# Moving a third of a sparse tile's dot products behind the last one-hot job in a two-layer encoder kernel

**Profiler page.** How to read it: one execution, slowest core, us unless ns; L and a number is a source line. 1 busy time by engine, 2 the same in 40 slices (tenths; PEclk the granted TensorE clock), 3 DMA queues, 4 the chain that set the end, 5 groups by cost and what they waited for, 6 DMA issues and landing times. The chain is left out here.

```text
span 3689.4 us, 52493 instructions
## 1 busy us (share of the span) xinstructions
PE 3476.9 (94%) x17778; PEld 3039.5 (82%) x17778; DVE 2601.2 (71%) x5086; ACT 1414.0 (38%) x2400; POOL 1647.8 (45%) x1144
## 2 busy tenths in 40 slices
PE   7988989989999999999988889899999999999999
PEld 5566878989999988888864767789999999888887
DVE  7855341699999468888788544407999993788886
ACT  4255433434333333333332544333333333333332
POOL 3731514466766532222146325245666765322221
PEclk9999999999999999999989999999999999999999
DMA  4103313679898999999730033137798979999996
GB/s 148 29 24 115 105 49 104 211 276 311 326 330 296 302 363 362 352 357 350 256 110 21 24 126 103 52 103 254 261 331 300 343 280 302 387 352 356 353 350 234
DMA packets 337918, 858.46 MB, mean 233 GB/s; under 512 B 36896, under 2 KB 157088, under 8 KB 334240
## 3 DMA queue, kind: packets, MB, share of 16 engines
q1 hardware_dynamic: 227104, 536.89, 43.7%
q0 software_dynamic: 73728, 268.47, 19.0%
q10 hardware_dynamic: 36864, 50.35, 3.7%
HBM read 743.37 MB, written 112.20 MB: 232 GB/s over the span
## 5 line engine op out<-in xcount | busy, mean ns | idle before, releaser
L1884 POOL DMA_INDIRECT t_stages<-in_peer_v,t_idx x256 | 258.2, 1009 | 730.5 <-DVE pair L2095 715.4
L1871 POOL TENSOR_TENSOR t_ul<-t_u,t_uh 128x1024 fp32r<-128x1024 f32 x168 | 402.1, 2394 | 224.7 <-ACT t_uh L1788 224.0
L2130 PE MATMUL pair<-h_high,t_uh 128*128 128x384 f32 x1376 | 474.7, 345 | 17.9 <-PEq L119 12.1
L2165 PE MATMUL pair<-h_high,t_ah 128*128 128x512 f32 x1536 | 475.3, 391 | 9.9 <-DVE h_high L2084 9.9
L2165 PE MATMUL pair<-t_v_early,t_ah 128*128 128x512 f32 x1536 | 472.8, 389 | 0.0
L2130 PE MATMUL pair<-h_low,t_uh 128*128 128x384 f32 x1376 | 463.1, 337 | 0.0
L2130 PE MATMUL pair<-h_high,t_ul 128*128 128x384 f32 x1376 | 462.8, 336 | 0.0
L297 POOL TENSOR_TENSOR x_w_low<-x_w_raw,x_w_high 128x512 fp32r<-128x512 f32 x128 | 175.9, 1383 | 431.4 <-ACT x_w_high L290 231.9
L1798 ACT ACTIVATE t_act<-pair 128x384 f32<-128x384 f32 x256 | 125.8, 491 | 585.1 <-PE pair L2130 585.0
L2165 PEld LDWEIGHTS pair<-h_high,t_ah 128*128 128x128 f32 x1536 | 289.7, 189 | 70.9 <-issue 10.7
L2165 PEld LDWEIGHTS pair<-t_v_early,t_ah 128*128 128x128 f32 x1536 | 288.3, 188 | 59.7
(11 more groups left out here) (436 smaller groups left out, 8133.0 us busy)
## 6 DMA issues: line engine op xcount, KB each, us to landing
t_u<-in_peer_u SPq DMA_DIRECT2D x256, 512.0 KB, 8.4
t_stages<-in_peer_v SPq DMA_DIRECT2D x256, 512.0 KB, 5.4
acts<-t_act ACTq DMA_DIRECT2D x256, 192.0 KB
gates<-t_stages SPq DMA_DIRECT2D x96, 512.0 KB, 7.5
t_stages<-acts SPq DMA_DIRECT2D x256, 192.0 KB, 5.5
t_stages<-gates SPq DMA_DIRECT2D x32, 768.0 KB, 7.9
t_u<-gates SPq DMA_DIRECT2D x32, 768.0 KB, 7.3
p_w_raw<-in_peer_wq SPq DMA_DIRECT2D x64, 256.0 KB, 3.0
```

Of the source, the lines that this page charges most:

```text
L1871: e.tensor_tensor(ul[n % U_SLOTS], u[:, n % U_SLOTS, :, :], uh[n % U_SLOTS].bitcast(F32), ALU.subtract).then_inc(u_split, 1)
L1884: e.indirect_dma_start(value_slot[j % V_SLOTS], None, v_rows, bass.IndirectOffsetOnAxis(ap=idx[:, j:j + 1], axis=0)).then_inc(value_got[j ...
L2130: mm = e.matmul(out, a[n % U_SLOTS][:, q, :], b[:, 1:TT, q, :], start=(q == 0 and m == 0), stop=(q == KT - 1 and m == 2))
L2165: mm = e.matmul(k.bank[2 * t + half][:, :], l[:, s, (t - 1) * P:t * P], r[s][:, half * 512:(half + 1) * 512], start=(begins and m == 0), s ...
```

**Starting point.**

| What | Value |
|---|---|
| Median of 3 runs | 3702.85 us (3700.3 to 3708.14) |
| Profiled execution | 3691.16 us, its span 3689.4 us |
| Mean granted TensorE clock | 0.976 |
| TensorE (PE) busy | 3476.9 us, 94% |
| VectorE (DVE) busy | 2601.2 us, 71% |
| GpSimd (POOL) busy | 1647.8 us, 45% |
| ScalarE (ACT) busy | 1414.0 us, 38% |
| DMA | 858.46 MB, mean 233 GB/s |

**Computes.**

```python
def peer_ffn(h, w_query, sub_keys, u_tab, v_tab):
    q = (h @ w_query).reshape(B, L, PEER_HEADS, 2, PEER_HALF)
    s = jnp.einsum('blhtd,htnd->blhtn', q, sub_keys, preferred_element_type=F32)
    s1, i1 = lax.top_k(s[:, :, :, 0], PEER_TOPK)
    s2, i2 = lax.top_k(s[:, :, :, 1], PEER_TOPK)
    cand_s = (s1[..., :, None] + s2[..., None, :]).reshape(B, L, PEER_HEADS, PEER_TOPK * PEER_TOPK)
    top_s, pos = lax.top_k(cand_s, PEER_TOPK)
    gate = jax.nn.softmax(top_s, axis=-1)
    ...
        u = u_tab[i_blk]
        a = jax.nn.gelu(jnp.einsum('tkd,td->tk', u, h_blk, preferred_element_type=F32))
        return jnp.einsum('tk,tkd->td', (g_blk * a).astype(h.dtype), v_tab[i_blk])
```

**Patch.** Eight dots fewer stand in each of the three routings (10 instead of 18), and 24 follow behind the last `spread`. The plan of times starts at chunk 15 instead of 12, gives the late dots 0.3 chunks each, and the three one-hot blocks start at chunks 31, 63 and 95. The first six gathers stand two each behind the splits of chunks 14, 15 and 16. In the value phase the loads of chunks 4 to 7 come ahead of the wait for all activation stores, each with a wait for the one store that it reads.

```diff
-    START = {1: 30, 2: 63, 3: 96}
+    START = {1: 31, 2: 63, 3: 95}
...
-        ROUTE_DOTS = {0: 0, 1: 18, 2: 18, 3: 18}
+        ROUTE_DOTS = {0: 0, 1: 10, 2: 10, 3: 10}
+        LATE_DOTS = 24
         JOB_DOTS = {1: 24, 2: 24, 3: 26}
...
-            times, at = [], 12.0
+            times, at = [], 15.0
             for t in range(1, TT):
                 n = ROUTE_DOTS[t]
                 end = START[t] - 1.0
...
                 at = START[t] + JOBS / 2
+            times += [at + 0.3 * (x + 1) for x in range(LATE_DOTS)]
             return times
...
-            return 15 if j < R_SLOTS else math.ceil(times[j - R_SLOTS] + 1) + 2
+            return 14 + j // 2 if j < R_SLOTS else math.ceil(times[j - R_SLOTS] + 1) + 2
...
                 load_gates(0, 1)
+                for n in range(RING, BODY):
+                    e.wait_ge(a_stored[n % A_SLOTS], 16 * (n // A_SLOTS + 1))
+                    chunk(0, n, False)
                 for slot in range(A_SLOTS):
                     e.wait_ge(a_stored[slot], 16 * (NKEY // A_SLOTS))
                 e.wait_ge(stored[1], 16 * (PIECES - 1) * (TT - 1))
-                for n in range(RING, BODY):
-                    chunk(0, n, False)
...
                 for t in range(1, TT):
                     route(t)
                     spread(t)
+                dot(LATE_DOTS)
```

**Effect.** Run time went down by 0.98%.

The changed kernel takes 3667.07 us (median of 4 runs, 3659.79 to 3669.85) against 3701.57 us (4 runs, 3696.98 to 3708.14) on the same chip: the ratio is 0.9902, with a 95% interval of 0.9881 to 0.9923. The forecast of 3673 us and the sign hold. Its terms are each off by a few us, partly in opposite directions, and some of its reasons don't hold as they were written.

What follows compares the result with a forecast made beforehand. TensorE, busy 94% of the span, was taken as the bound, so only its waits and slow clock could be won. -32.6 - 12.1 - 12.7 + 28 = -29.4 us gave 3673 us, range 3648 to 3697 us.

Steps and rivals of the forecast that it cites:

- routing and first gathers: Expert stage: TensorE's waits for DVE's routing go (-32.6 us), and early waits for POOL's low parts go (-12.1 us).
- late dots and gathers: Chunks 111 to 120: 24 late gathers cost TensorE 14 us per layer, +28 us (bounds 13 and 46); late dots are covered.
- seam: Start of value phase: earlier activation loads remove 9.9 us of TensorE waits and two clock drops, -12.7 us.
- so 9.1 us of DVE work leave each: Routing: eight dot products fewer, at 1.14 us apart, shorten each routing by 9.1 us.
- the 4 us left standing: Routing: allowance of 4 us of waits kept for the four tight routings (bounds 0 and 16).
- rival (b): Routings stay late: long small operations make four tight routings each about 2.5 us late; 12 us given back, 3685 us; chance 0.14.
- upper bound of 22.9: Late gathers: loss per layer if DMA engines move 25.0 MB at 387 GB/s, including some three clock drops.
- Rival (a): Late gathers hide: only POOL's 6.4 us per layer lost, 3658 us, or nothing lost, 3645 us; chance 0.13.
- (c): Late stretch: DMA engines give only 343 GB/s with gate stores, 31.1 us lost per layer; no change, 3708 us; chance 0.07.
- (d): Late gathers go only at 3.4 us each, POOL waits for finished dots, 39 us lost per layer; slower, 3723 us; chance 0.06.
- Issued then and landing 5.5 us later, by 3158: Seam: value chunk 4's activation load, issued when the first value split ends at 3151.2 us, lands well before 3163.9.
- What would show it: Signs: no routing wait over 2.5 us, no seam or early low-part waits; late waits some 10 us per layer, DMA full.

Runs made afterwards that it cites:

- e11: Changed kernel with 14 dots per routing and 12 late instead of 10 and 24, on another chip than e6: 3643.51 us, ratio to before 0.9861.
- e6: Changed kernel with 14 dots per routing and 12 late instead of 10 and 24: 3639.19 us, ratio to before 0.9832.
- e10: The changed kernel again, unedited, on a second chip: 3659.85 us, ratio to before 0.9896.
- e3: Kernel before with only the first six gathers regrouped, two each behind the splits of chunks 14 to 16: 3694.76 us against 3699.05.
- e5: Changed kernel with 18 dots per routing as before and none late: 3685.3 us.
- e1: Changed kernel whose 24 late gathers per layer fetch 64 values per token instead of 1024, with as many gathers issued: 3650.57 us.
- e2: Changed kernel whose 24 late gathers per layer fetch 512 values per token instead of 1024: 3638.87 us.
- e4: Kernel before with only the seam edit: loads of value chunks 4 to 7 wait for one store each, ahead of the wait for all: 3681.01 us.

**Why the prediction was right, and where it was not.**

The terms can be set against stages, since e11 is the change nearly without late gathers' waits and with routings in time. Its expert stages sum to 1249.1 us (those of e6, the same kernel with one routing late, to 1254.1), before's to 1298.7, the changed kernel's to 1273.3, in e10 too:

| Term, both layers | forecast | measured | with the other profile |
|---|---|---|---|
| routing and first gathers | -44.7 | -49.6 (before to e11) | -44.6 (e6) |
| late dots and gathers | +28 | +24.2 (e11 to changed) | +19.2 (e6) |
| seam | -12.7 | -7.2 (value phases) | -10.8 (e10) |
| sum | -29.4 | -32.6 | -36.2 (e10) |

The signs and the order of the terms came out as forecast. That the sum lies within some 3 to 7 us is in part luck: routing and late gathers came out better than forecast and the seam worse.

*Routing.* The waits go, as forecast, but the lateness was reckoned from the dots alone ("so 9.1 us of DVE work leave each") and from one row wait of 2.0 us, and was mis-sized. A dot itself costs 1.05 us, near the 1.14; what was left out is that fewer dots also meant 3.6 us less of operations stretched by POOL's splits and 3.2 us less of waiting for rows, in the mean of six routings. A routing came out 15.2 us shorter, and its choice 6.6 to 6.8 us early instead of 0.2 to 1.8. The small operations of the earlier trace rows were read as scatter, and the 4 us left standing and rival (b) rest on that; the large part of the scatter has one cause, the splits, and it shrank. Without those 4 us the forecast's two terms make -48.7, against the -49.6 of e11. With the margin that came of it the edit moved more dots than it needed: e6 and e11 put four back into each routing at almost no wait. Routing 1 was said to have "some 13 us to spare" and has 6.6 and 6.8: TensorE, which loses its early waits, comes to the transposes sooner.

*First gathers.* The overrun of 1.8 us does hide in POOL's lead in the changed kernel. e3 shows that the regrouping alone would not have done it: it is worth 8.9 of the 12.1 us and leaves the second wait, and the rest comes with the later plan of times (e5), as the term's last step (gathers held until a dot is done) had it.

*Late dots and gathers.* 14 us per layer forecast, 12.1 measured. The choice between the bounds was near, with its reason: POOL's issues alone cost 4.5 us (e1; forecast 6.4) and the bytes another 7 (e1 and e2 to the change), less than the upper bound of 22.9. The engines gave 407 GB/s where 387 was assumed, but by the same working that lowers the bound only to 19.6 us; why the bytes cost less than that no run shows. Rival (a) is excluded, and (c) and (d) too: the waits came to 9.1 and 7.2 us per layer, above (a)'s limit of 6 and far below 25, and POOL's waits for finished dots, on which (d) rests, to 1.7 us. Rival (b) is excluded by the transposes, none of which waits. The Trainium skill's 358 GB/s for one core (DMA: Bandwidth & Descriptors, Specifications) does not hold for this mix either: both windows of 52 us lie above it.

*Seam.* The step that missed is "Issued then and landing 5.5 us later, by 3158". It misses even alone: in e4 the activations of chunks 4 and 5 of the second layer land in 9.3 and 12.1 us, the gates behind them in 9.1, at a DMA share of 1.03 and 403 GB/s from 3138.5 to 3178.5 us. TensorE loses only 0.3 and 0.4 us by that, so the term came to 11.8 of 12.7 us there in spite of the step.

```profile
t_stages<-acts SPq DMA_DIRECT2D x1, 192.0 KB, 12.1
...
t_stages<-gates SPq DMA_DIRECT2D x1, 768.0 KB, 9.1
```

The chain of waits of the changed kernel, then of e10, shows the same two loads, the activations of chunk 5 and the gates:

```profile
3132.68 12.30 DMA t_stages<-acts
...
3148.58 11.52 DMA t_stages<-gates
```

```profile
3125.26 12.16 DMA t_stages<-acts
...
3141.01 9.23 DMA t_stages<-gates
```

The activations take as long in all three; what is later in the changed kernel are the gates, and the wait comes back with them (DVE waits 3.11 us for them at 3160.19, TensorE 2.13 us at 3162.50). In e10 they land almost as early as in e4, and TensorE waits 0.4 us. So the same kernel falls short of the term by 5.5 us in one profile and by 1.9 in the other. The forecast took the landing times from the kernel before and did not ask what the loads find in the queues. That the late gathers delay the gates is likely, since e4 and e5, which have none, wait 0.4 us at most, but not shown: e1, with next to none of their bytes, waits 1.3 us in its first layer.

*What would show it.* No transposes wait, no early low part waits, late waits of some 10 us per layer in three to four pieces with the clock down behind the longer ones and DMA full: all seen. As to "no wait of the value phase at the seam": there were waits of 1.7 and 2.1 us, in e10 of 1.0 and 0.4.

What stays open: what decides how many operations a routing has stretched (two to five in e5, three and five in the same routing of e11 and e6). It would need the phase of POOL's splits against each routing's start, which no run set by hand.

**What to carry to other kernels.**

Price work that is taken out of a chain of small VectorE operations by what it does to their meetings with GpSimd and to the chain's waits for transfers too, not by its own duration alone: here these two were 6.8 of 15.2 us. When work is moved to a place where an engine is idle, ask of its transfers where the queues are full and what is loaded next behind them: half of the bytes cost nothing here, the second half 7 us per layer. Take two profiles of one kernel before a wait of 1 or 2 us is explained: the seam's wait was 3.8 us in one and 1.4 in the other. Then move back as much as the margin that was won allows.

**What was not expected of the hardware.**

- Small VectorE operations of 0.2 to 0.3 us last up to 3.07 us and end 0.09 us behind the end of a GpSimd split, three times in a row within 9 us (2779.93 to 2788.33, kernel before). All 278 stretched ones end so, within 0.08 to 0.18 us, and none at the end of a gather.
- Tables, row gathers and gate stores together were moved at 407 GB/s over 52 us, above the 387 of the fullest stretch seen before; at that load a 512 KB table was 16.9 us under way, and with half the gathers' bytes, at a share of 0.98, 5.2 us (median).
